# A hybrid decoder layer: where branch A's result is kept, where its root is read, and which engine copies the turned probabilities

**Profile.** The page is one execution under the profiler, slowest core; times in us unless marked ns, Lnnn a source line. Parts: engine busy times, 40 slices in busy tenths (PEclk is TensorE's granted clock), DMA queues, the critical chain, the costliest instruction groups (busy, mean ns, idle before and its releaser), DMA issues.

```text
span 2519.0 us, 30473 instructions
## 1 busy us (share of the span) xinstructions
PE 2489.0 (99%) x11454; PEld 2054.3 (82%) x11454; DVE 2039.0 (81%) x2362; ACT 1061.6 (42%) x1297; POOL 0.2 (0%) x4
## 2 busy tenths in 40 slices
PE   9999999999999999999999999999999999999998
PEld 8888888888888888888887788888878887888787
DVE  8797788578787877878888887789878897898875
ACT  5343333333333333333334333344444445655644
POOL 0000000000000000000000000000000000000000
PEclk9999999999999999999999999999999999999999
DMA  8255434686667657666435545545565556887665
GB/s 320 94 192 192 152 129 146 201 309 210 232 232 256 227 196 249 234 247 216 156 104 195 201 165 192 177 158 181 188 223 202 167 185 204 268 280 247 214 229 203
DMA packets 182887, 514.58 MB, mean 204 GB/s; under 512 B 14033, under 2 KB 59346, under 8 KB 179026
## 3 DMA queue, kind: packets, MB, share of 16 engines
q1 hardware_dynamic: 87872, 342.63, 39.7%
q10 hardware_dynamic: 94866, 169.95, 19.3%
HBM read 416.06 MB, written 96.47 MB: 203 GB/s over the span
## 4 chain that ended last, share of the span: by engine, by line
PE 88%; DVE 6%; DMA 3%; issue 1%; ACT 1%; DVEq 0%; SPq 0%; ACTq 0%
PE proj L611 12%; PE proj L613 12%; PE proj L612 12%; PE sc_ps L611 6%; PE sc_ps L613 6%; PE sc_ps L612 6%; PE tr_ps L611 6%; PE tr_ps L613 6%; PE tr_ps L612 6%; PE o_ps L613 4%; PE o_ps L612 4%; PE o_ps L611 4%; DVE w_lo L1523 2%; DMA raw<-s_dram 2%; PE tr_ps L653 1%
## 5 line engine op out<-in xcount | busy, mean ns | idle before, releaser
L995 ACT ACTIVATE w_hi<-raw 128x1024 fp32r<-128x1024 f32 x296 | 314.0, 1061 | 435.5 <-PE proj L613 137.6
L1523 DVE TENSOR_TENSOR w_lo<-raw,w_hi 128x1024 fp32r<-128x1024 f32 x296 | 361.2, 1223 | 159.2 <-ACT w_hi L995 158.3
L995 ACT ACTIVATE w_hi<-kb 128x1024 fp32r<-128x1024 f32 x280 | 297.0, 1061 | 439.0 <-PE proj L613 154.6
L1523 DVE TENSOR_TENSOR w_lo<-kb,w_hi 128x1024 fp32r<-128x1024 f32 x280 | 342.6, 1223 | 115.9 <-ACT w_hi L995 115.5
L611 PE MATMUL proj<-act_hi,w_hi 128*128 128x512 f32 x1024 | 405.8, 396 | 1.8 <-DVE w_lo L1567 1.8
L613 PE MATMUL proj<-act_hi,w_lo 128*128 128x512 f32 x1024 | 399.5, 390 | 0.0
L612 PE MATMUL proj<-act_lo,w_hi 128*128 128x512 f32 x1024 | 398.6, 389 | 0.0
L1044 ACT ACTIVATE w_hi<-raw 128x1024 fp32r<-128x1024 f32 x128 | 135.5, 1058 | 280.1 <-PE proj L613 277.5
L611 PEld LDWEIGHTS proj<-act_hi,w_hi 128*128 128x128 f32 x1024 | 192.8, 188 | 40.6 <-DVE w_lo L1567 2.1
L613 PEld LDWEIGHTS proj<-act_hi,w_lo 128*128 128x128 f32 x1024 | 192.2, 188 | 41.3
L612 PEld LDWEIGHTS proj<-act_lo,w_hi 128*128 128x128 f32 x1024 | 192.5, 188 | 38.2
(11 more groups left out here) (315 smaller groups left out, 4887.8 us busy)
## 6 DMA issues: line engine op xcount, KB each, us to landing
raw<-wg SPq DMA_DIRECT2D x128, 512.0 KB, 3.9
raw<-wst SPq DMA_DIRECT2D x128, 512.0 KB, 4.7
kb<-wg SPq DMA_DIRECT2D x28, 2048.0 KB, 7.7
ssum<-ws ACTq DMA_DIRECT2D x24, 2048.0 KB, 9.9
s_dram<-ssum ACTq DMA_DIRECT2D x24, 2048.0 KB, 7.6
raw<-s_dram SPq DMA_DIRECT2D x96, 512.0 KB, 4.2
raw<-ws SPq DMA_DIRECT2D x72, 512.0 KB, 3.6
kb<-wg SPq DMA_DIRECT2D x56, 512.0 KB, 6.4
```

The source lines that it names most:

```text
L995: nc.scalar.activation(w_hi[r % RING][:, :], src, ACT.Copy).then_inc(hi_done, 1)
L1523: tt(w_lo[r % RING][:, :], src, w_hi[r % RING][:, :].bitcast(f32), ALU.subtract).then_inc(lo_done, 1)
```

**Old kernel.**

| | us |
|---|---|
| median of 3 executions | 2517.28 (2513.91 to 2517.62) |
| the profiled execution, its own time | 2520.8 |
| its span in the profile | 2519.0 |
| TensorE busy (PE) | 2489.0 (99%) |
| VectorE busy (DVE) | 2039.0 (81%) |
| ScalarE busy (ACT) | 1061.6 (42%) |

**Reference program.**

```python
h = rmsnorm(x)
aq, ak, av, az, b_qkv..., bz, cb, cc, cx, cz, gates = split(h @ w_in)
# branch A, per head: two softmax maps, lambda, causal mask with ALiBi
p = softmax(s0) - lam * softmax(s1)
oa = rmsnorm(p @ v, subln_g) * (1 - lam_init)      # mean over the head's 128 channels
ya = oa * silu(az)
# branch B, per head: three groups (window, dilation) = (128,1), (512,4), (2048,16)
ob = sum_g weight_g * (softmax(s_g) @ v_g);  yb = ob * silu(bz)
# branch C: short gated convolution
merged = sum over branches of gate * (y @ w_branch)
out = rmsnorm(x + merged @ w_out, final_g)
```

**Modification.** The copy of branch A's result out of its PSUM bank `o_ps` is gone: ScalarE squares it from the bank, and the normalization (`norm_o`) reads the bank and frees it. The scaling of the summed squares on VectorE (`mean_o`) is gone: ScalarE's root reads the bank of sums, with scale and bias in the same instruction, and the bank counts as free when the root is done. The turned probabilities of groups 1 and 2 are copied by ScalarE, with a semaphore of their own (`tg_free`).

```diff
@@ TensorE @@
             def turn(i, idx, tiles):
-                pe.wait_ge(t_free, TURNS * i + (idx + 1))
+                copied, n = turns_freed(i, idx)
+                pe.wait_ge(tg_free if copied else t_free, n)
...
             def values_b(i):
-                pe.wait_ge(t_free, TURNS * i + (2 + TURNS))
+                pe.wait_ge(t_free, len(TURN_SPLIT) * i + (1 + len(TURN_SPLIT)))
+                pe.wait_ge(tg_free, len(TURN_COPY) * i + (1 + len(TURN_COPY)))
...
                     if w == K0:
                         if not fresh:
-                            pe.wait_ge(sq_read, i)
+                            pe.wait_ge(sd_ready, i)
                         turn_block(h, AK)
@@ ScalarE @@
             def turned_b(i, c):
                 turned(i, TURN_P[c], pt_b[0][:, :, c, :], 4)
+                act.wait_ge(t_ready, TURNS * i + (TURN_P[c] + 2))
+                nc.scalar.activation(pt_g[:, :, c, :], tr_ps[1][:, 0:2 * P].rearrange("p (n q) -> p n q", n=2),
+                                     ACT.Copy).then_inc(tg_free, 1)
...
             def squares_o(i):
-                act.wait_ge(o_free, 2 * i + 2)
-                nc.scalar.activation(sq_a[:, :], o_a[:, :], ACT.Square)
-                nc.scalar.activation(sq_hi[:, :], o_a[:, :], ACT.Square).then_inc(sq_ready, 1)
-
-            def root_o(i):
-                nc.scalar.activation(inv_a[:, :], sq_a[:, :], ACT.Sqrt).then_inc(sd_ready, 1)
+                act.wait_ge(silu_done, 2 * i + 1)
+                act.wait_ge(o_ready, 2 * i + 1)
+                nc.scalar.activation(sq_a[:, :], o_ps[:, :], ACT.Square)
+                nc.scalar.activation(sq_hi[:, :], o_ps[:, :], ACT.Square).then_inc(sq_ready, 1)
+
+            def root_o(i, bank):
+                act.wait_ge(sq_summed, i + 1)
+                nc.scalar.activation(inv_a[:, :], bank[:, :], ACT.Sqrt, scale=1.0 / P, bias=eps[:, :]).then_inc(sd_ready, 1)
                 act.wait_ge(sd_ready, i + 1)
...
                     if w == K0:
                         if not fresh:
-                            act.wait_ge(sq_read, i)
-                            root_o(i - 1)
+                            root_o(i - 1, pb[h.bank(AK)])
                         high_turn(h, AK)
@@ VectorE @@
-            def turned_whole(i, idx, dst, n):
-
-                dve.wait_ge(t_ready, TURNS * i + (idx + 1))
-                nc.vector.tensor_copy(dst, tr_ps[idx % 2][:, 0:n * P].rearrange("p (n q) -> p n q", n=n)).then_inc(t_free, 1)
-
...
             def norm_o(i):
-                link(stt(o_a[:, :], o_a[:, :], gsub[:, :], inv_a[:, :], ALU.mult, ALU.mult))
+                stt(o_a[:, :], o_ps[:, :], gsub[:, :], inv_a[:, :], ALU.mult, ALU.mult).then_inc(o_free, 1)
...
-            def copy_o(i):
-                dve.wait_ge(o_ready, 2 * i + 1)
-                nc.vector.tensor_copy(o_a[:, :], o_ps[:, :]).then_inc(o_free, 1)
-
-            def mean_o(i, bank):
-                dve.wait_ge(sq_summed, i + 1)
-                ts(sq_a[:, :], bank[:, :], 1.0 / P, EPS, ALU.mult, ALU.add).then_inc(sq_read, 1)
...
-                    if w == K0 and not fresh:
-                        mean_o(i - 1, pb[h.bank(AK)])
                     split(t)
```

More of the change, by code:

```diff
@@ L189, with turns_freed @@
 TURN_SPLIT = [0, 1, 2, 3, 4, 6, 8, 10]
+TURN_COPY = [5, 7, 9, 11]
+def turns_freed(i, idx):
+    back = (idx - 2) % TURNS
+    kind = TURN_COPY if back in TURN_COPY else TURN_SPLIT
+    return kind is TURN_COPY, len(kind) * i + (kind.index(back) + 2 if idx >= 2 else 1)
 SPLIT_AT = (0, 2, 4)
@@ L383, in program @@
         s_ready, s_free = sem("s_ready"), sem("s_free")
-        t_ready, t_free = sem("t_ready"), sem("t_free")
+        t_ready, t_free, tg_free = sem("t_ready"), sem("t_free"), sem("tg_free")
         o_ready, o_free = sem("o_ready"), sem("o_free")
         biased, exp_done, p_ready = sem("biased"), sem("exp_done"), sem("p_ready")
+        silu_done = sem("silu_done")
         th_ready, sq_ready, sd_ready, y_ready = sem("th_ready"), sem("sq_ready"), sem("sd_ready"), sem("y_ready")
@@ L391, in program @@
         a_turned, a_hi = sem("a_turned"), sem("a_hi")
-        sq_summed, sq_read = sem("sq_summed"), sem("sq_read")
+        sq_summed = sem("sq_summed")
         va_in, vb_in, vg_in, vh_done, vl_done = sem("va_in"), sem("vb_in"), sem("vg_in"), sem("vh_done"), sem("vl_done")
@@ L660, in values_a @@
             def values_a(i):
-                pe.wait_ge(t_free, TURNS * i + (2 + 4))
+                pe.wait_ge(t_free, len(TURN_SPLIT) * i + (1 + 4))
                 pe.wait_ge(vl_done, 2 * i + 1)
@@ L842, in free_g @@
                 if q == QUADS_V + 1 and p == P1:
-                    return t_free, [TURNS * HEADS + 2] * 2
+                    return tg_free, [len(TURN_COPY) * HEADS + 1] * 2
                 if CHAIN[p] == ON_X:
@@ L991, in _ @@
             act.sem_inc(osum_stored, 16)
+            act.sem_inc(tg_free, 1)
             def hi_of(r, src):
@@ L1351, in _ @@
                         if n == 3:
-                            act.wait_ge(sq_read, HEADS)
-                            root_o(HEADS - 1)
+                            root_o(HEADS - 1, pb[0])
                             turned_b(HEADS - 1, 1)
@@ L1516, in _ @@
             dve.sem_inc(o_free, 1)
-            dve.sem_inc(t_free, 2)
+            dve.sem_inc(t_free, 1)
             nc.vector.memset(rstd[:, :], 0.0).then_inc(warm_set, 1)
@@ L1747, in silu @@
                 dve.wait_ge(th_ready, 2 * i + (idx + 1))
-                link(stt(blk[w][:, :], th[:, :], 1.0, blk[w][:, :], ALU.add, ALU.mult))
+                stt(blk[w][:, :], th[:, :], 1.0, blk[w][:, :], ALU.add, ALU.mult).then_inc(silu_done, 1)
+                dve.wait_ge(silu_done, 2 * i + (idx + 1))
             def join_b(i):
@@ L1761, in turned_b @@
                 turned(i, TURN_P[c], *[t[:, :, c, :] for t in pt_b], 4)
-                turned_whole(i, TURN_P[c] + 1, pt_g[:, :, c, :], 2)
+                dve.wait_ge(t_ready, TURNS * i + (TURN_P[c] + 2))
             def low_v(n, tile):
@@ L1772, in norm_o @@
             def norm_o(i):
-                link(stt(o_a[:, :], o_a[:, :], gsub[:, :], inv_a[:, :], ALU.mult, ALU.mult))
+                stt(o_a[:, :], o_ps[:, :], gsub[:, :], inv_a[:, :], ALU.mult, ALU.mult).then_inc(o_free, 1)
             def join_a(i):
+                dve.wait_ge(o_free, 2 * i + 2)
                 dve.wait_ge(y_stored[0], 16 * i + 16)
                 stt(y_a[:, :], o_a[:, :], 0.5, blk[AZ][:, :], ALU.mult, ALU.mult).then_inc(y_ready, 1)
-            def copy_o(i):
-                dve.wait_ge(o_ready, 2 * i + 1)
-                nc.vector.tensor_copy(o_a[:, :], o_ps[:, :]).then_inc(o_free, 1)
-            def mean_o(i, bank):
-                dve.wait_ge(sq_summed, i + 1)
-                ts(sq_a[:, :], bank[:, :], 1.0 / P, EPS, ALU.mult, ALU.add).then_inc(sq_read, 1)
             def low_squares(i):
@@ L1839, in head @@
                     if last and w == 9:
-                        copy_o(i)
                         turned_b(i, 0)
@@ L2011, in _ @@
             head(fixed(0))
-            links = 3 * (steps["n"] - before - 2 * len(SUMS_FIRST) + 8) + 2 * len(SUMS_LOOP)
+            links = 3 * (steps["n"] - before - 2 * len(SUMS_FIRST) + 6) + 2 * len(SUMS_LOOP)
             with dve.Fori(0, 2) as j:
@@ L2031, in _ @@
                         if n == 3:
-                            mean_o(HEADS - 1, pb[0])
                             turned_b(HEADS - 1, 1)
@@ L2037, in _ @@
                             inverse_a(HEADS - 1)
+                            norm_o(HEADS - 1)
                         if n == 4:
@@ L2050, in _ @@
                             comb_3((8, 9, 11).index(n))
-                        if n == 12:
-                            norm_o(HEADS - 1)
                         if n == 13:
```

**Estimate beforehand.** TensorE was taken as the limit in the heads, busy 734.68 of 740.00 us. Waits of 25.2 us, less 2.3 and some 2 us, gave net 21 us: 2517.3 + 21 = 2538 us, range 2531 to 2544.

**Effect.** Change in run time: +1.2%.

| | before | after |
|---|---|---|
| median of 4 executions, us | 2517.45 (2513.91 to 2521.03) | 2548.84 (2547.29 to 2549.87) |
| the profiled execution: own time, span | 2520.8, 2519.0 | 2548.0, 2546.2 |
| TensorE busy, and span less busy | 2489.0, 30.0 | 2495.6, 50.6 |
| VectorE busy | 2039.0 | 2018.6 |

The ratio is 1.0116, 95% interval 1.0104 to 1.0128: slower, by 31 us.

The account below looks back on a forecast made before the run.

Parts of the forecast that it names:

- one wait at 3.3 us: TensorE, before turning branch A's key, waits for ScalarE's split, table load and root: 3.2 us, about 3.3 with the signal.
- the longer waits where a transfer held ScalarE up: Where a transfer kept ScalarE from the root, TensorE now waits too: 2.1 us in all.
- seven waits were put at 25.2 us: Waits at the key's turning in all heads but the first: 23.1 us, with the transfer delays 25.2 us.
- 2.3 us for the wait for the scaling: TensorE's earlier wait for VectorE's scaling at the key's turning, taken off the added waits: 2.3 us.
- some 2 us of other waits for VectorE: TensorE's other waits shrink as VectorE gets ahead while TensorE stands still: some 2 us taken off.
- Net 21 us: 2517.3 + 21 = 2538: Added waits in the heads less the two reliefs, put on the time before: 21 us slower, 2538 us.
- The strongest way to end on the other side: Only the root exposed, 4.4 us, against 5.3 us idle removed: about 2516 us; chances: faster 0.02, within 0.2% 0.03.
- The work taken off VectorE: In the heads VectorE loses 3.0 us a head; this gives back at most TensorE's 5.3 us of idle time.

**Why the slowdown was foreseen and its size was not.**

- The main cause of the 31 us (2517.45 to 2548.84) is the place of ScalarE's square root in its order. TensorE may turn the next head's key only when the bank of sums has been read, and the reader is now the root instead of VectorE's scaling of the sums. The root stands behind a weight split that can't begin before TensorE has ended its multiply. With VectorE's scaling put back and all else changed, the kernel took 2519.32 us beside 2519.02 for the kernel before; with the root's change alone it took 2553.98; with the root moved ahead of the split, 2520.68.
- The forecast had one wait at 3.3 us: a split of 1.06, a table load of 1.28, a root of 0.63 and a signal. This was right: 3.15 us in four heads of seven, and once 3.21. The split, the load and the root have the same durations after, but for the root with its scale and bias (0.69). With the longer waits where a transfer held ScalarE up, seven waits were put at 25.2 us and measured 24.1 (longest 4.6).
- It took off 2.3 us for the wait for the scaling, which is gone, and some 2 us of other waits for VectorE. In the heads these went from 3.0 to 2.1 us, 0.9 and not 2. Net it had 21 us, and the idle time of TensorE grew by 20.6 us (30.0 to 50.6). So the sum of the waits was right, helped by luck: the waits at the turning were put 1.1 us too high and the relief as much.
- The step that failed is "Net 21 us: 2517.3 + 21 = 2538". It priced a wait of TensorE at its idle time only, and put the lower clock behind it at nothing without a reason. Behind three of the seven waits the granted clock was at 0.50, a matmul started every 0.43 us, not every 0.23, and TensorE was busy 6.6 us longer for the same work. Together 20.6 + 6.6 = 27.2 us, the distance of the two profiled spans. With the root's change alone six of seven waits were followed by the low clock, and TensorE was busy 13.2 us longer than before; with the root moved ahead of the split it was 1.1 us, and the clock did not fall in the heads. So the clock's share comes with the waits and goes with them: over the same matmuls of the heads, some 2.1 to 2.6 us for each fall of the clock, with one, three and six falls in three kernels.
- The trace of the kernel before held the sign of it. Over the heads its clock was at 1.00, but behind them a wait of 2.11 us (to 1348.89 us) and one of 1.94 us (to 2083.10 us) were each followed by a clock of 0.50. Waits of 3.3 us could be expected to do the same.
- The remaining 4 us between 27.2 and 31.4 are the spread of the executions: the profiled one of before was 3.4 us above the median, that of after 0.8 us below. Of the 10.8 us between 2538 and 2548.84 the clock is thus 6.6, and most of the rest is this spread.
- The strongest way to end on the other side (the load and the split done before TensorE arrives, only the root exposed, about 2516 us) didn't happen, since ScalarE's split there waits for TensorE's multiply. With the table loaded ahead of the split the waits still came to 14.1 us and the time to 2531.73 us.
- The work taken off VectorE was said to bring at most what TensorE idles in the heads, 5.3 us. With the scaling put back, VectorE worked 16 us less than before and the time was the same (ratio 1.0002, 0.9992 to 1.0012), so a gain of at most 2 us is left.
- Left open: why the clock fell behind some waits of 3.15 us and not behind others. Waits of the same length in the same place of two kernels differed in it: one of 3.15 us near 709 us was followed by a clock of 1.00 in the whole change and of 0.50 with the root's change alone.

**What to carry to other kernels.**

Before an operation is moved to an engine that has time to spare, look at what stands ahead of it in that engine's order: here a split that waits for TensorE's own multiply, so that the idle engine was the latest of all to read the bank. Price such a wait at its length plus the lower clock that can follow it: 20.6 us more idle time came with 6.6 us of slower matmuls here, and 23.4 with 13.2 where the root's change was made alone. Look for the price in the whole trace of the kernel before, not only in the stretch that changes. A reader of a bank that TensorE needs next belongs ahead of work that waits for TensorE; two lines swapped brought the time from 2548.84 to 2520.68 us.

**What the runs showed of the hardware.**

- Waits of TensorE amid matmuls that otherwise follow on each other were followed by a granted clock of 0.50 in some cases and of 1.00 in others, with no length that parts them. It fell to 0.50 behind waits of 1.94 and 2.11 us in the kernel before, of 2.72 with the table loaded early, and of 3.15 and 4.63 in the whole change. It stayed at 1.00 behind waits of 2.42 and 2.71 us with the table loaded early, and of 3.15 and 3.66 in the whole change. The low clock lasted for some 3 to 7 us, and one fall cost some 2.1 to 2.6 us of busy time.
- Each table load between the exponentials and the root took 1.28 us, and the root began 0.01 us after it (706.95 + 1.28 = 708.23, root at 708.24). The Trainium skill, "ScalarE: Activation LUTs", What ACT_TABLE_LOAD costs, has the same 1283 ns for the load and adds about 1380 ns of drain, 2.66 us in all. Here no such time stands behind the load, nor ahead of it: the split ended at 706.93 and the load began at 706.95. The measurement decides: a change of table cost 1.28 us.
- The root of 128x512 took 632 ns from a tile in SBUF without scale and bias, and 688 ns from the bank with both, each right behind a table load. With the table loaded early, and no load right ahead of it, the same root from the bank took 670 ns.
